# One output-projection piece kept on chip, with a U ring of six rows instead of eight

**Trace summary.** How to read it: one execution, slowest core, us unless ns; L and a number is a source line. 1 busy time by engine, 2 the same in 40 slices (tenths; PEclk the granted TensorE clock), 3 DMA queues, 4 the chain that set the end, 5 groups by cost and what they waited for, 6 DMA issues and landing times.

```text
span 3534.4 us, 35434 instructions
## 1 busy us (share of the span) xinstructions
PE 2634.4 (75%) x11810; PEld 1284.3 (36%) x11810; DVE 2374.2 (67%) x6243; ACT 433.3 (12%) x980; POOL 2393.4 (68%) x2118
## 2 busy tenths in 40 slices
PE   6658676788867798797766777797877778767656
PEld 5634123553432344362232223463332234313211
DVE  4686667667678786767478765867478766847642
ACT  1101100113101231111001110111001110000000
POOL 0155776667757776657767777657767776677876
PEclk8879779898888989899889888999888999988799
DMA  6478999999999999999999999999999999999999
GB/s 252 169 277 313 367 349 408 352 397 369 366 404 362 380 348 408 407 400 377 380 411 402 388 377 409 395 412 395 381 410 397 396 399 407 397 408 384 322 410 371
DMA packets 372025, 1321.73 MB, mean 374 GB/s; under 512 B 60674, under 2 KB 72130, under 8 KB 351618
## 3 DMA queue, kind: packets, MB, share of 16 engines
q0 software_dynamic: 304128, 1107.43, 81.0%
q1 hardware_dynamic: 67714, 212.03, 15.4%
HBM read 1311.41 MB, written 7.88 MB: 373 GB/s over the span
## 4 chain that ended last, share of the span: by engine, by line
POOL 26%; PE 25%; DMA 22%; DVE 15%; issue 10%; SPq 2%; ACT 1%; DVEq 0%; POOLq 0%; ACTq 0%
POOL v_ring L818 13%; POOL u_ring L805 12%; DMA v_ring<-down_rows,codesT 12%; PE ps L863 8%; PE ps L927 6%; DMA u_ring<-up_rows,codes 6%; DMA wbuf<-weights 4%; DVE u_ring L1775 3%; DVE arena L1745 3%; PE ps L917 2%; PE ps L1127 2%; PE ps L1180 2%; DVE idx L1745 1%; DVE top_c L1745 1%; DVE top_v L1745 1%
## 5 line engine op out<-in xcount | busy, mean ns | idle before, releaser
L863 PE MATMUL ps<-v_ring,Z 128*32 128x512 f32 x4096 | 1324.0, 688 | 606.6 <-DMA v_ring<-down_rows,codesT 479.3
L1775 DVE CUSTOM_DVE_ANT_0 u_ring<-u_ring,xn 128x1024 f32<-128x1024 f32 x1056 | 1260.7, 1219 | 596.0 <-DMA u_ring<-up_rows,codes 595.5
L805 POOL DMA_INDIRECT u_ring<-up_rows,codes x1056 | 1191.4, 1128 | 676.6 <-issue 305.8
L818 POOL DMA_INDIRECT v_ring<-down_rows,codesT x1056 | 1200.8, 1137 | 449.3 <-issue 297.9
L863 PEld LDWEIGHTS ps<-v_ring,Z 128*32 128x32 f32 x4096 | 242.9, 118 | 1404.0 <-DMA v_ring<-down_rows,codesT 836.4
L927 PE MATMUL ps<-wbuf,xT 128*128 128x256 f32 (+2 forms) x1184 | 287.4, 401 | 64.8 <-DMA wbuf<-weights 36.5
L1127 PEld LDWEIGHTS ps<-xT,wbuf 128*128 128x128 f32 x2176 | 269.0, 202 | 160.8 <-issue 106.8
L1127 PE MATMUL ps<-xT,wbuf 128*128 128x128 f32 (+1 forms) x2176 | 292.1, 290 | 38.9 <-DMA wbuf<-weights 38.8
L927 PEld LDWEIGHTS ps<-wbuf,xT 128*128 128x128 f32 (+1 forms) x1184 | 226.8, 198 | 139.8 <-DMA wbuf<-weights 41.1
L1745 DVE MAX8 vals<-arena 128x8 f32<-128x128 f32 (+1 forms) x288 | 69.0, 280 | 113.9 <-ACT arena L1560 113.3
L917 PE MATMUL ps<-wbuf,kT 128*128 128x256 f32 (+1 forms) x480 | 104.7, 371 | 0.0
(11 more groups left out here) (332 smaller groups left out, 2358.2 us busy)
## 6 DMA issues: line engine op xcount, KB each, us to landing
wbuf<-weights SPq DMA_DIRECT2D x142, 1024.0 KB, 8.3
u_ring<-up_rows,codes POOLq DMA_INDIRECT x1056, 8.6
v_ring<-down_rows,codesT POOLq DMA_INDIRECT x1056, 8.8
u_ring<-weights SPq DMA_DIRECT2D x8, 1024.0 KB, 14.7
v_ring<-weights SPq DMA_DIRECT2D x8, 1024.0 KB, 14.9
wbuf<-weights SPq DMA_DIRECT2D x9, 768.0 KB, 7.5
resid<-x_prompt SPq DMA_DIRECT2D x8, 512.0 KB, 7.0
table<-decay_in SPq DMA_DIRECT2D x8, 512.0 KB, 10.3
```

The source lines that it names most:

```text
L805: pool.indirect_dma_start(out=u_ring[:, i % U_RING, :], out_offset=None, in_=up_rows, in_offset=bass.IndirectOffsetOnAxis(ap=codes[:, t % ...
L818: pool.indirect_dma_start(out=v_ring[:, v % V_RING, :], out_offset=None, in_=down_rows, in_offset=bass.IndirectOffsetOnAxis(ap=codesT[:, t ...
L863: mm = pe.matmul(acc[32 * c:32 * c + 32, half, :], (Zs if t == TILES else Z)[:, at:at + GS], v_ring[:, v % V_RING, half * 512:(half + 1) * ...
L1775: dve.tensor_tensor_reduce(u, u, xn[:, t % 2], 1.0, 0.0, ALU.mult, ALU.add, dots[:, k:k + 1]).then_inc(dot_done, 1)
```

**Old kernel.**

- median of 3 runs: 3536.87 us
- span of the profiled execution: 3534.4 us
- TensorE busy: 2634.4 us (75%)
- VectorE busy: 2374.2 us (67%)
- GpSimd busy: 2393.4 us (68%)
- ScalarE busy: 433.3 us (12%)
- moved by DMA: 1321.73 MB, mean 374 GB/s

**Task.**

```python
h = x + jnp.concatenate([mla_out, ret_out], -1) @ w_o          # 1024 x 1024, output projection
q = (xb @ w_peer_q).reshape(n, PEER_HEADS, 2, PEER_QDIM // 2)  # 1024 x 2048
...                                                            # top 16 experts for each of 8 heads
act = gelu(einsum('nd,nhkd->nhk', xb, peer_u[experts]))        # 128 U rows per token
return einsum('nhk,nhkd->nd', g * act, peer_v[experts])        # 128 V rows per token
```

**Patch.**

`U_RING` goes from 8 to 6 and a tile `held` of 8 KB a partition is added. Piece 12, the first of the output projection, is loaded into it once, for tile 0, and read from there by every later tile, with no further load. Of the pieces that tile 0 places in ring memory, piece 9 moves to the two streaming buffers, and pieces 13 to 19 take the homes below; the buffers' turns shift for the pieces that follow.

```diff
--- before.py
+++ after.py
@@ -25,12 +25,13 @@
 K = 16
 SLOTS = H * K
 GROUPS, GS = 4, 32
-U_RING, V_RING = 8, 9
+U_RING, V_RING = 6, 9
 PIECE = 256
 N_IN, N_LAT, N_O, N_PQ = 10, 2, 4, 8
 O_0 = N_IN + N_LAT
 PQ_0 = O_0 + N_O
 PIECES = PQ_0 + N_PQ
+HELD, HELD_HOME = O_0, 9
 S_TILE = 1
 B_TILES = (2, 3)
 HOSTS = (2, 4, 6)
@@ -97,10 +98,13 @@
 
     homes, uses, last, turn = {}, {}, {}, 0
     for t, w in piece_order():
-        if t == 0 and 2 <= w < N_IN:
+        if w == HELD:
+            homes[t, w] = (HELD_HOME, 0, None)
+            continue
+        if t == 0 and 2 <= w < HELD_HOME:
             b = w
-        elif t == 0 and O_0 <= w < O_0 + 8:
-            b = w - O_0 + 2
+        elif t == 0 and HELD < w < HELD + 8:
+            b = w - HELD + 1
         else:
             b, turn = turn % 2, turn + 1
         homes[t, w] = (b, uses.get(b, 0), last.get(b))
@@ -282,6 +286,7 @@
 
         u_ring = sb("u_ring", [P, U_RING, D])
         v_ring = sb("v_ring", [P, V_RING, D])
+        held = sb("held", [P, DC * PIECE])
         codesT = sb("codesT", [P, 2, SLOTS], U32)
         coefT = sb("coefT", [P, 2, GS])
         Z = sb("Z", [P, GS * GS])
@@ -298,8 +303,9 @@
             b = PIECE_HOME[t, w][0]
             if b < 2:
                 return wbuf[:, b].rearrange("p c n -> p (c n)")
-            ring = (u_ring, v_ring)[(b - 2) // 4]
-            at = 2 * ((b - 2) % 4)
+            if b == HELD_HOME:
+                return held[:]
+            ring, at = (u_ring, 2 * (b - 2)) if b < 5 else (v_ring, 2 * (b - 5))
             return ring[:, at:at + 2, :].rearrange("p a d -> p (a d)")
 
         def weights_of(t, w):
@@ -611,12 +617,12 @@
             loaded = set()
 
             def load_piece(t, w):
-                if (t, w) in loaded:
+                if (t, w) in loaded or (w == HELD and t):
                     return
                 loaded.add((t, w))
-                b, _, held = PIECE_HOME[t, w]
-                if held:
-                    sp.wait_ge(piece_done, PIECE_AT[held] + 1)
+                b, _, before = PIECE_HOME[t, w]
+                if before:
+                    sp.wait_ge(piece_done, PIECE_AT[before] + 1)
                 n = {N_IN: 2 * 768, N_IN + 1: 2 * 512}.get(w, DC * PIECE)
                 sp.dma_start(piece_of(t, w)[:, 0:n], weights[w][:, 0:n]).then_inc(w_in_buf[b], 16)
```

**Forecast.** The prediction took the kernel to be bound by its DMA transfers where the change acts. It summed 3536.9 - 21.5 (saved loads) + 14 (depth) + 1 (tile 0) = 3530.4, rounded to 3530 us, range 3502 to 3575.

**Outcome.** Change in run time: +0.76%.

| | before | after |
|---|---|---|
| median | 3538.45 us (4 runs) | 3563.9 us (4 runs) |
| ratio of the runs, 95% interval | 1 | 1.0076 [1.0053, 1.0100] |
| span of the profiled execution | 3534.4 us | 3571.6 us |
| moved by DMA | 1321.73 MB, 374 GB/s | 1313.34 MB, 368 GB/s |

The kernel became 0.76% slower, some 27 us. The eight loads are gone, 8.4 MB of them, but the rate at which the rest moved fell from 374 to 368 GB/s.

What follows compares the result with a forecast made beforehand.

Steps and rivals of the forecast that it cites:

- The saved loads: First output-projection piece, tiles 1 to 7 and sample tile: eight loads fewer, 8.4 MB at 2.57 us per MB, saving 21.5 us.
- The cost of depth: U ring, VectorE away: two rows fewer lengthen GpSimd's waits for dots, at most 275 us; 5% taken as lost, 14 us.
- The counter-case: GpSimd's waits: the queue hides less, 55 us reaches DMA as idle time, end near 3571 us; slower by over 0.3%: 0.32.
- In steady flow some four of the ring's rows are in use, and six suffice: U ring: a row needs 8.6 us to land and about 1.2 us for its dot, against 2.55 us per U and V pair.
- some 8.6 us of transfers stand queued against a wait: GpSimd's waits for dots where VectorE is away: about 8.6 us of queued transfers keep the DMA share from falling much.
- tile 0, with one early home fewer, costs 1 us: Tile 0: it keeps the load of the first output-projection piece but has one early home fewer, given 1 us.

**Why the prediction was wrong.**

**The outcome and its cause.** The change made the kernel 0.76% slower (ratio 1.0076, interval 1.0053 to 1.0100), where 3530 us, a slight gain, had been forecast. The main cause is the U ring. With six rows instead of eight, and nothing else changed, the kernel took 1.0108 times as long (1.0077 to 1.0138), 38 us, and GpSimd's waits for dots went from 181.8 to 370.9 us, as they did in the full change (376.5 us). The saved loads by themselves paid for none of this: with the loads of the first output piece gone and the rings as before, the ratio was 1.0010 (0.9994 to 1.0027). The two parts add up to 1.012, somewhat over the 1.0076 of the whole; the intervals meet, so there may be no difference to explain. If there is one, the full change has something that neither part had: with the first piece held in memory of its own, the third piece is loaded ahead of its use. TensorE waits 3.8 us for it instead of 15.6, and the output projections of tiles 1 to 7 take 149 us together, against 166 before and 167 with the ring of six alone. That was not run by itself.

**The saved loads were put on the path at 21.5 us, "as DMA sets the pace": this step failed.** It took one price per MB, 2.57 us, from the whole run, and put it on loads in a stage that had not been looked at. The DMA share near 1 was read in the routing stage; the first piece is loaded ahead, in the attention stage. In the one such stage looked at, that of tile 4, GpSimd sets the pace: 68 gathers in 100 us, busy 79.3 us with 20.4 us of gaps between them, without the load, and 69 gathers with it. Gathers and loads together ask for some 383 GB/s there (an estimate from 69 gathers and two pieces), less than the 411 GB/s reached in routing, so the load fills capacity that the gathers leave free, and without it the rate fell from 385 to 371 GB/s. The same 8.4 MB taken away as the third output piece, which is loaded among four pieces in a stretch of 408 GB/s, brought 25 us (15 to 35). That is the predicted price in another place, but not proof of it: GpSimd is full there too, gathers and loads ask for some 511 GB/s (an estimate from 31 gathers and four pieces in 40 us), so bytes do count, and at the same time 15.6 us of TensorE's waits for this piece went away. Which of the two made the 25 us is open. Taking away all four output pieces, 33.6 MB, brought 43 us (31 to 55), half of the 86 us that the price gives. The Trainium skill, in "Perfetto Trace Analysis", section "What 'DMA-bound' means", counts a full sequencer of the issuing engine as a way to be DMA-bound of its own, beside full DMA engines. The trace agrees for the attention stage: 99.7 of 100 us of GpSimd's track are gathers and the gaps between them.

**The cost of depth was put at 14 us, 5% of 275 us, with the queue of transfers hiding the rest: the mechanism was right, and this term was mis-sized.** It measured 38 us (27 to 49), and it is the larger part of the miss. That two rows fewer lengthen the waits for dots was forecast with 275 us as the most, and it was 189 us (370.9 less 181.8); a fifth of that reached the end. Nor did only the 55 old waits grow: there were 113. The counter-case that the prediction named, a fifth of 275 us lost and an end near 3571 us, lies near the 3563.9 us measured partly by luck: its 55 us for the depth were too many, and its 21.5 us for the loads too.

**"In steady flow some four of the ring's rows are in use, and six suffice": nearly so, and not what decides.** After the change only 19 of 107 waits for dots, 31 of 376.5 us, ended on a dot that had itself waited for its row to land (3 waits and 4.9 us before). The depth is spent in VectorE's absences: 301 of the 376.5 us ended with the first dot after a pause of over 4 us. In one of them, in the routing of tile 4, VectorE was away from the dots for 12.85 us before and 12.0 us after, and GpSimd stood for 4.35 us before and 7.61 us after. Two rows more for V, so that the two rings held 17 rows as before, did not help (1.0093, 1.0058 to 1.0128), since GpSimd issues U and V in turn and the shorter allowance stops both. A ring of seven rows cost 1.0028 (1.0007 to 1.0048).

**That some 8.6 us of transfers stand queued against a wait: too much.** It was read from the landing of a gather, a median over all stages, as if all of it were queue. The landing of U gathers in the kernel before, shortest, median and longest:

```profile
DMA to landing us min/median/max: 4.4/8.6/24.1
```

A gather that landed fastest still took 4.4 us, so about half of the median, 4.2 us (an estimate, the one less the other), is what queued work adds. In the stage of tile 7's slots, where few weight loads fill in, the rate fell from 383 to 367 GB/s. The Trainium skill, in "Perfetto Trace Analysis", section "DMA Instruction — SWDGE (GPSIMD)", says that the profiler ends such an instruction when its descriptors are written, not when the data has moved. The trace agrees: 1306 of the 2112 gathers have rows of at most 0.95 us on GpSimd, while the median landing of a U gather comes 8.6 us after its issue, so the length of the row does not tell how full the queue is.

**That tile 0, with one early home fewer, costs 1 us: cannot be seen.** Tile 0's experts ended at 707.1 us after and 712.5 us before, but in the six other kernels, whose homes in tile 0 are as many as before, they ended anywhere from 702.4 to 711.8 us.

**What to carry to other kernels.**

Price a saved transfer in the stage in which it runs. Add up what the engine that issues the other transfers asks for there, and the loads: if that is less than the rate reached elsewhere, and that engine has no room to start anything sooner, the saved bytes only lower the rate. Look also at who waits for the load that is saved, and whether the change lets another load come earlier. A ring's depth is to be set against the consumer's longest absences, not against the landing time in steady flow, and where one engine feeds two rings in turn, the shorter allowance stops both.

**What the runs showed of the hardware.**

- The DMA share is not a measure of how much more could be moved. In one kernel it read 0.93 at 342 GB/s, 0.95 at 338 GB/s and 1.03 at 412 GB/s: where the share missed 1 by 5 to 7%, a rate higher by a fifth was reached elsewhere.
- A shorter queue did not make GpSimd's gathers cheaper to issue: with 33.6 MB of loads gone, landing fell from 8.6 to 7.4 us and GpSimd's busy time only from 2393.4 to 2386.6 us. What makes its gathers longer than 0.94 us in some stages was not tried.
